# Attention and recurrence computed at points inside the projections, with VectorE multiplying the recurrence's queries by their decays

### Which function is being tuned?

```python
def token_mixers(p, pc, b_gate, norm_g, rpb, cos, sin, rows, need_ctx):
    ...
    y_m, yc_m = mlstm_group(qm, km, vm, om, gm, qmc, kmc, vmc, omc, gmc, b_gate, norm_g, cos, sin, need_ctx)
    y_n, yc_n = neighborhood_attention(qn, kn, vn, qnc, knc, vnc, rpb, rows, need_ctx)
    y = jnp.concatenate([y_m, y_n], axis=-1)
...
def mlstm_scan(q, k, v, log_i, log_f, state):
    ...
        s = jnp.einsum('bhtd,bhsd->bhts', qc, kc) * w_intra
        num = w_prev[..., None] * jnp.einsum('bhtd,bhde->bhte', qc, C) + jnp.einsum('bhts,bhse->bhte', s, vc)
        qn = w_prev * jnp.einsum('bhtd,bhd->bht', qc, n) + jnp.sum(s, axis=-1)
        h = num / jnp.maximum(jnp.abs(qn), jnp.exp(-m_t))[..., None]
...
def neighborhood_attention(q, k, v, qc, kc, vc, rpb, rows, need_ctx):
    ...
        p = jax.nn.softmax(s, axis=-1).astype(v.dtype)
        ...
        return jnp.einsum('bhqrk,bhrkd->bhqd', p_loc, v_r) + jnp.einsum('bhqc,bhcd->bhqd', p_ctx, vch)
```

### Which lines change?

- The stages `mlstm` and `na_attention` are gone. Each projection slot has four points, two within its units (`middle`) and two after them (`after`), 56 points in a layer. At each point every engine runs `mixer_point`: attention units from point 14 on, the recurrence's states at points 38 to 42, its eight units from point 44 to 52, and the first half of the head norms at 49 to 53. The second half ends after the last projection.
- The slots are put in the order: attention's queries, keys and values for half of the heads, the same for the other half, then the recurrence's keys, values, queries and output gates.
- `weigh_queries` moves from GpSimd to VectorE, as one instruction for each unit in place of two for each head pair. GpSimd's triangle masks are one instruction for two heads.
- The modulation's ring has three tiles, not five; ten late tiles are multiplied out ahead of the points, the others at points 14 to 37.
- A unit's matmuls for tokens all come before those for the context, whose accumulator is one bank and no longer two. Attention's values are multiplied for each unit, not for each head pair. The output gate is computed with tanh in place of sigmoid.

The core of the diff: TensorE's projections, its recurrence outputs and its points; VectorE's products and its points and the loop over them; GpSimd's part. ScalarE's and SyncE's parts follow the same points and are cut.

```diff
-MOD_RING = 5
+MOD_RING = 3
...
+        NA_FIRST, KEYS_TURN, STATES, UNITS_FROM = 14, (35, 36, 37), (38, 39, 41, 42), 44
...
+                elif s == 12:
+                    sp.wait_ge(rows_out, 32 * (l + 1))
+                    sp.wait_ge(nO, NA0[l + 1])
+                    load_weights(l, 0)
+                    load_weights(l, 1)
+                    load_query_weights(l, 0)
+                    load_weights(l, 2)
+                    load_query_weights(l, 1)
+                    load_weights(l, 3)
...
+            def project(rhs_x, rhs_c=None, normed=None, after=None, middle=None):
+
+                r = wait_slot()
+                for f in range(2):
+                    wait_acc()
+                    for k in range(8):
+                        if normed is not None and f == 0:
+                            pe.wait_ge(h_ready, normed + k + 1)
+                        mm = pe.matmul(acc(w.unit), slot_cols(r, k, f * P, P), rhs_x(k), start=k == 0, stop=k == 7)
+                        if k == (3 if rhs_c is None else 5) and middle is not None:
+                            middle(f)
+                    if rhs_c is not None:
+                        wait_ctx()
+                        for k in range(8):
+                            mm = pe.matmul(acc_ctx(w.unit), slot_cols(r, k, f * P, P), rhs_c(k), start=k == 0, stop=k == 7)
+                    mm.then_inc(half_done, 1)
+                    w.unit += 1
+                    if after is not None:
+                        after(f)
...
+            def unit_outputs(l, u):
+
+                p, tl, _, _ = unit_parts(l, u)
+                pe.wait_ge(qs_ready, 8 * l + u + 1)
+                if u:
+                    pe.wait_ge(num_read, 8 * l + u)
+                opened = False
+                for n, t in enumerate(tl):
+                    for d in range(2):
+                        if has_state(t, d):
+                            for i in range(2):
+                                hp = slice(64 * i, 64 * i + 64)
+                                pe.matmul(out_cols(i, 2 * n + d), QW[u % 4][hp, d, n * P:(n + 1) * P], state(p, t, d)[hp, :],
+                                          start=not opened, stop=False, skip_group_check=True)
+                            opened = True
+                for i in range(2):
+                    pe.wait_ge(p_ready, 16 * l + 2 * u + i + 1)
                     for n, t in enumerate(tl):
+                        for d in range(2):
+                            mm = pe.matmul(out_cols(i, 2 * n + d), WB[u % 4][:, i, d, n * P:(n + 1) * P], VM[:, t, 2 * p + i, :],
+                                           start=False, stop=True, skip_group_check=True)
+                mm.then_inc(pv_done, 1)
...
+            def mixer_point(l, pt):
+
+                k, n, u = pt - NA_FIRST, len(na_units(l)), pt - UNITS_FROM
+                if pt in (11, 12):
+                    value_turn(l, pt - 11, 0)
+                    value_turn(l, pt - 11, 1)
+                if pt == 13:
+                    gates_turn(l)
+                if pt in (23, 25):
+                    pe.wait_ge(nY, NA0[l] + k - 3)
+                    value_turn(l, (pt - 19) // 2, 0)
+                if rotation(pt) is not None:
+                    if rotation(pt) < 4:
+                        pe.wait_ge(nY, NA0[l] + min(k - 3, n))
+                    rope(l, rotation(pt))
+                if k % 2 == 0 and 4 <= k <= n + 2:
+                    if pt in (24, 26):
+                        pe.wait_ge(kv_copied, 11 * l + (pt - 20) // 2 * 2 + 2)
+                    if rotation(pt - 1) is not None:
+                        pe.wait_ge(rope_done, 8 * l + rotation(pt - 1) + 1)
+                    na_values(l, k - 4)
+                    na_values(l, k - 3)
+                if 0 <= k - 2 < n:
+                    na_turn(l, k - 2)
+                if 0 <= k < n:
+                    na_scores(l, k)
+                if pt in (23, 25):
+                    value_turn(l, (pt - 19) // 2, 1)
+                if pt in KEYS_TURN:
+                    key_turn(l, pt - KEYS_TURN[0])
+                if pt in STATES:
+                    state_parts(l, STATES.index(pt))
+                if 1 <= u <= 8:
+                    unit_outputs(l, u - 1)
+                if 0 <= u < 8:
+                    unit_scores(l, u)
...
+                for s in range(14):
+                    def middle(f, s=s):
+                        mixer_point(l, 4 * s + 2 * f)
+
+                    def after(f, s=s):
+                        mixer_point(l, 4 * s + 2 * f + 1)
+
+                    if s in (8, 9, 12, 13):
+                        project_tokens(lambda k, t: H[:, k, t * P:(t + 1) * P], ctx_on or s < 10, after, middle)
+                    else:
+                        need_c = ctx_on or s not in (0, 3, 10, 11)
+                        project(xq, cq if need_c else None, 16 * l if s == 0 else None, after, middle)
                     if s == 0:
                         gates(l)
-                for s in range(6):
...
+                turn_y([lambda t, i=i: HS[:, i, t, :] for i in range(4)], ctx_on,
+                       lambda i: pe.wait_ge(hs_ready, 2 * l + i // 2 + 1))
                 for p in range(2):
                     pe.wait_ge(acc_free[p], w.unit // 2)
-                mlstm(l)
-
                 pe.wait_ge(num_read, 8 * l + 8)
-                na_attention(l)
-                pe.wait_ge(hs_ready, l + 1)
...
+            def unit_weights(l, u):
+
+                p, tl, n, t0 = unit_parts(l, u)
+                for i in range(2):
+                    x = WB[u % 4][:, i, :, 0:n]
+                    dve.wait_ge(w_exp, 16 * l + 2 * u + i + 1)
+                    dve.wait_ge(s_ready, 8 * l + u + 1)
+                    dve.tensor_tensor(x, x, bank(3 + i, n).unsqueeze(1).to_broadcast([P, 2, n]), ALU.mult)\
+                       .then_inc(p_ready, 1)
+
+            def weigh_queries(l, u):
+
+                p, tl, n, t0 = unit_parts(l, u)
+                dve.wait_ge(qw_in[u % 4], loaded(l, u))
+                dve.wait_ge(rope_done, 8 * l + 4 + p + 1)
+                x = QW[u % 4][:, :, 0:n]
+                dve.tensor_tensor(x, x, QM[:, p, t0:t0 + n].unsqueeze(1).to_broadcast([P, 2, n]), ALU.mult).then_inc(qs_ready, 1)
...
+            def late_modulation(pt):
+
+                if pt == NA_FIRST:
+                    dve.wait_ge(gates_T, 1)
+                done = 10 + sum(rotation(x) is None for x in range(NA_FIRST, pt))
+                if pt in (36, 37):
+                    ring_tiles(0, done + pt - 36, 2, mod_junk[1])
+                elif pt < 36 and rotation(pt) is None:
+                    ring_tiles(0, done, 1, mod_junk[1])
+
+            def mixer_point(l, pt):
+
+                k, n, u = pt - NA_FIRST, len(na_units(l)), pt - UNITS_FROM
+                if 0 <= k < n:
+                    na_extremes(l, k)
+                if 1 <= k <= n:
+                    na_normalise(l, k - 1)
+                if rotation(pt) is not None:
+                    rope(l, rotation(pt))
+                if l == 0 and pt < 38:
+                    late_modulation(pt)
+                if pt == 28:
+                    dve.wait_ge(kv_turned, 11 * l + 8)
+                    dve.memset(VM[:, :, :, HD:HD + 1], 1.0).then_inc(vm_ones, 1)
+                if pt in STATES:
+                    carry_states(l, STATES.index(pt))
+                if 1 <= u <= 8:
+                    unit_finish(l, u - 1)
+                if 0 <= u < 8:
+                    weigh_queries(l, u)
+                    unit_weights(l, u)
+                if pt in (49, 52):
+                    ln_center(l, (pt - 49) // 3)
+                if pt in (51, 53):
+                    ln_variance(l, (pt - 51) // 2)
+                if pt == 53:
+                    ln_scale(l, 0)
+                    ln_gate(l, 0)
...
                 if ctx_on:
-                    ring_tiles(0, 0, MOD_TILES - MOD_FIRST)
-                    read_modulation(0, MOD_FIRST, MOD_TILES)
-                dve.memset(VM[:, :, :, HD:HD + 1], 1.0).then_inc(vm_ones, 1)
-                skip(14, 28)
-                rope(l)
-                dve.wait_ge(gates_Ts, l + 1)
-                for p in range(4):
-                    carry_states(l, p)
-                mlstm(l)
-                na_attention(l)
-                skip(0, 4)
-                dve.wait_ge(nY, NV0[l + 1])
+                    ring_tiles(0, 6, 4, mod_junk[0])
+                for pt in range(NA_FIRST, 56):
+                    mixer_point(l, pt)
+                    if ctx_on and pt == 37:
+                        read_modulation(0, MOD_FIRST, MOD_TILES)
+                ln_scale(l, 1)
+                ln_gate(l, 1)
+                skip(14, 32)
+                dve.wait_ge(nY, NA0[l + 1])
...
+                def add_triangles(u):
+
+                    p, tl, n, t0 = unit_parts(l, u)
+                    pool.wait_ge(w_in[u % 4], loaded(l, u))
+                    for d in range(2):
```

(205 more changed lines are left out.)

760 lines of the change are left out of this document (302 added, 458 removed).

### What does the profiler show before the change?

How to read it: one execution, slowest core, us unless ns; L and a number is a source line. 1 busy time by engine, 2 the same in 40 slices (tenths; PEclk the granted TensorE clock), 3 DMA queues, 4 the chain that set the end, 5 groups by cost and what they waited for, 6 DMA issues and landing times. The chain is left out here.

```text
span 3587.3 us, 38162 instructions
## 1 busy us (share of the span) xinstructions
PE 3414.6 (95%) x14824; PEld 2468.4 (69%) x14824; DVE 1931.6 (54%) x3428; ACT 690.2 (19%) x1456; POOL 959.6 (27%) x768
## 2 busy tenths in 40 slices
PE   5999979999999999988999999999999999999999
PEld 4567955555555556766788874788886545688887
DVE  5841386767665531177655466754535345665542
ACT  2111352101001111143211115111101113311110
POOL 0102313223333100133344410344431010134442
PEclk9999679999999999969999999999999999999999
DMA  5432311233331111231222221122222221022222
GB/s 234 137 108 74 112 39 42 99 115 114 115 104 58 65 59 52 65 100 46 73 83 89 88 82 65 64 94 83 84 92 94 76 79 40 13 71 94 83 86 91
DMA packets 56915, 301.58 MB, mean 84 GB/s; under 512 B 6720, under 2 KB 6848, under 8 KB 30624
## 3 DMA queue, kind: packets, MB, share of 16 engines
q1 hardware_dynamic: 45216, 260.87, 21.6%
q0 software_dynamic: 6528, 18.75, 1.7%
q10 hardware_dynamic: 4992, 19.53, 1.5%
HBM read 294.27 MB, written 2.88 MB: 83 GB/s over the span
## 5 line engine op out<-in xcount | busy, mean ns | idle before, releaser
L627 PE MATMUL psum<-H,ring 128*128 128x512 f32 x1312 | 618.0, 599 | 13.4 <-ACT H L1301 11.5
L652 PE MATMUL psum<-big,scratch 128*128 128x256 f32 (+1 forms) x2240 | 605.6, 426 | 0.0
L2411 POOL TENSOR_TENSOR scratch<-ring 128x512 f32<-128x512 f32 (+1 forms) x148 | 187.4, 1266 | 1526.0 <-PE psum L652 1203.1
L652 PEld LDWEIGHTS psum<-big,scratch 128*128 128x128 f32 x2240 | 425.6, 190 | 163.7
L652 PE MATMUL psum<-H,scratch 128*128 128x256 f32 (+1 forms) x1856 | 435.8, 389 | 4.0 <-ACT cb L1230 2.4
L652 PE MATMUL psum<-big,ring 128*128 128x256 f32 (+1 forms) x1520 | 405.6, 419 | 13.7 <-DVE big L1907 4.9
L627 PEld LDWEIGHTS psum<-H,ring 128*128 128x128 f32 x1312 | 249.8, 192 | 222.3 <-issue 205.2
L652 PEld LDWEIGHTS psum<-H,scratch 128*128 128x128 f32 x1856 | 350.6, 190 | 74.2 <-ACT cb L1230 8.2
L652 PE MATMUL psum<-H,ring 128*128 128x256 f32 (+1 forms) x1408 | 376.3, 412 | 9.6 <-ACT H L1301 4.2
L652 PEld LDWEIGHTS psum<-big,ring 128*128 128x128 f32 x1520 | 288.3, 190 | 116.6 <-DVE big L1907 6.5
L652 PEld LDWEIGHTS psum<-H,ring 128*128 128x128 f32 x1408 | 273.2, 195 | 85.4 <-issue 9.8
(11 more groups left out here) (351 smaller groups left out, 4217.9 us busy)
## 6 DMA issues: line engine op xcount, KB each, us to landing
ring<-in_wall SPq DMA_DIRECT2D x202, 1024.0 KB, 5.0
big<-in_wada SPq DMA_DIRECT2D x48, 512.0 KB, 3.6
big<-in_wada POOLq DMA_DIRECT2D x32, 512.0 KB, 4.8
big<-in_wada ACTq DMA_DIRECT2D x4, 2048.0 KB, 19.9
scratch<-in_rpb ACTq DMA_DIRECT2D x16, 512.0 KB, 4.0
H<-negd SPq DMA_DIRECT2D x5, 768.0 KB, 9.9
X<-in_xin SPq DMA_DIRECT2D x4, 768.0 KB, 12.0
H<-negd SPq DMA_DIRECT2D x5, 512.0 KB, 8.4
```

Of the source, the lines that this page charges most:

```text
L627: mm = pe.matmul(bank(b), lhsT, rhs_x(k0 + k), start=first, stop=last)
L652: mm = pe.matmul(fast_bank(st, q, b), lhsT, rhs(k), start=start and k == 0, stop=k == kt - 1, skip_group_check=True)
L2411: pool.tensor_tensor(s1, a21, a22, ALU.add).then_inc(combo_own, 1)
```

### What were the times without the change?

| what | before |
|---|---|
| time, median of 3 (range) | 3594.4 us (3594.09 to 3594.87) |
| profiled execution | 3589.44 us, span 3587.3 us |
| PE busy, of the span | 3414.6 us (95%) |
| DVE busy | 1931.6 us (54%) |
| POOL busy | 959.6 us (27%) |
| ACT busy | 690.2 us (19%) |
| mean granted TensorE clock | 0.965 |

### Did it help?

The kernel now needs 3.0% less time.

The changed kernel takes 3485.11 us at the median, against 3594.24 us before on the same chip. The ratio of the undisturbed runs is 0.9698, with a 95% interval of 0.9679 to 0.9717: about 109 us, or 3.0%, faster. One of the four runs of the change took 5044.29 us at a granted clock of 0.656 over the whole span, against 0.984 to 0.987 in the three others (3482.68 to 3485.20 us); it is left out of the ratio.

A forecast was written before the change was run, and what follows sets the result against it. TensorE was taken to bound the projections, busy 313.1 of 314 us at full clock. At most 131 us go; less about 8, 12 and some 8, about 103 remain: 3594 - 103 is about 3491 us, range 3462 to 3540.

The forecast's parts named there:

- What remains is busy time times granted clock: Recurrence and attention stages, both layers: of 314 us, TensorE's full-clock work of 183 us must remain, so at most 131 go.
- Tails, 12 us: After the last projection, where the second half of the head norms still ends: 12 us off the gain for two tails.
- Waits and clock inside the projections, 8 us: Mixed stretches: some 8 us off the gain where short recurrence matmuls lower the clock or a point awaits another engine.
- Extra matmuls of the values, 8 us: Attention on TensorE: about 8 us off the gain for the extra small matmuls of its values.
- The three deductions: Taken off the 131 us: about 8 for attention's values, 12 for tails, some 8 for lower clock or waits; about 103 left.
- VectorE keeps up: Layer 0's points: an attention unit costs VectorE at most 4.4 us, against 5.6 of projection and at most 3.4 of attention on TensorE.
- layer 1's shorter points might bind: Layer 1: VectorE's chain from a unit's outputs to the next unit's weights may bind, widening the range upward.
- GpSimd loses the queries: Recurrence: the queries' product leaves GpSimd for VectorE, costing VectorE about 0.95 us a unit in layer 0.
- The way to a slower kernel: Clock about half through a fifth of some 590 us mixed work: about 118 us more, 3609 us; slower by over 0.2%: 0.05.

### Why was the prediction right?

The main cause of the measured gain is that the work of recurrence and attention now stands between full-width projections, where it neither leaves TensorE idle nor pulls its granted clock down. From the first projection matmul to the first transpose of the output, both layers together became 112.4 us shorter: 49.2 us of idle time went, and TensorE's busy time fell by 63.2 us as the granted clock rose from 0.90 and 0.92 to 1.00.

- **What remains is busy time times granted clock.** The forecast took the 314 us of the four stages before, kept 183 us as the work at full clock, and so allowed at most 131 us. Measured in the spans: 106.3 us. (The windows that it read reach 14 us past the first transposes of the output; cut there, the same multiplication allows 129.) In one group of the recurrence's 65-column matmuls TensorE was busy for 0.23 us a matmul before, at a clock of 0.53, and for 0.12 in the changed kernel, at 1.00. With the recurrence put back behind the last projection the kernel took 3593.95 us; filling that stage with matmuls whose product is thrown away, some 116 us of work, added only 27.5 us, and its 65-column matmuls went from 418 to 275 ns. So the lower clock belonged to the stage and not to the matmuls, which is what the multiplication assumes.
- **Tails, 12 us.** The second half of the head norms does still end after the last projection. TensorE waits 8.1 us for it in both layers (for ScalarE's copies it waits 3.1 us, and waited 2.9 before), and behind the gap its clock is 0.50 for 8 us in layer 0 and 0.54 for 10.5 us in layer 1. The size was about right: 4.8 us of waits before the first transposes of the two layers and the 6.1 us that the kernel lost between layer 0's transposes and layer 1, 10.9 in all. That the clock falls in the gap and the next stage begins with it was not in the forecast.
- **Waits and clock inside the projections, 8 us.** Too much: the waits there are 4.1 us, all in layer 0, and the clock is 1.00 in both layers.
- **Extra matmuls of the values, 8 us.** Too much for the values: in layer 0 they are 160 instructions more and take 19.8 us, against 21.3 us before at the attention's lower clock of 0.82, which at full clock would be 17.5; about 2 us in layer 0. But TensorE's busy time fell by 63.2 us where the multiplication allowed 72, so some 9 us of work came on top in all. That this nears the 8 forecast is partly luck; where the rest of it comes from was not looked into. The three deductions came to 28 us where 25 were taken (131 less 106.3), and the 3491 us forecast were 6 above the 3485.11 measured.
- **VectorE keeps up.** It does. The forecast said that the queries' product would cost it about 0.95 us a unit in layer 0; its two groups there have means of 0.96 and 1.26 us, and TensorE waited 0.5 us for it in all. That layer 1's shorter points might bind did not happen: its window has 4.1 us of idle time, and 3.8 of it are the head norms' wait after the last projection.
- **GpSimd loses the queries.** True and without effect: with the product back on GpSimd the kernel took 3482.15 us, which the intervals don't tell from 3485.11.
- **The way to a slower kernel**, a clock at half through a fifth of the mixed stretches, did not come: the two windows, 799 us together, have a mean granted clock of 1.00. (The 590 us of work that this rival took as mixed counted some 230 us for layer 1's projections; they last 287, which would have made it about 9 us dearer.)

What stays open is how the gain divides between attention and recurrence. With the recurrence alone put behind the last projection the kernel was 109 us slower than the change, and with most of the attention alone run in one bunch between two projections 107 us, twice the gain together. The bare stages of the changed kernel are thus not those of before: units have one set of score banks where there were two, and behind the projections TensorE waited 30.0 us for VectorE's product of the queries and 34.2 us for head norms that before ran beside the attention. How much each of these adds was not measured; a kernel with the buffers of before at the new places was not tried. Nor were the modulation's new order, the single context bank or tanh for the output gate undone singly. But ahead of the recurrence before, TensorE was idle for only 2.9 us of the two layers' projections, so almost all of the 112.4 us came out of the recurrence and attention stages.

### What carries over to other kernels?

When stages with different limits follow one another, look for the one in which TensorE is full at full clock, and put the others' small matmuls between its own. This trace agrees with the Trainium skill's page "Perfetto Trace Analysis", section "Optimization Strategy", which says that kernels whose bound changes over time may gain by interleaving those regimes: here 3.0%.

Estimate what such a move can give from busy time times granted clock of the stages, stage by stage; the mean clock of the kernel before, 0.965, hides two stages at about 0.5. A cover also pays for simpler buffers: in layer 0 the recurrence's units with single banks took about 11 us each when bare, against 9 with two sets before, and under the projections TensorE waited 0.5 us for all of them together. That the single banks are what makes them slower bare is not shown, as VectorE's new product stands in the same chain.

### What did the runs show of the hardware?

A product of VectorE and one of GpSimd stretch each other. From the timeline of the changed kernel (columns: start, us, engine, line, operation, tiles, count), the head norms of layer 0 beside GpSimd's combinations:

```profile
483.16 1.28 POOL L2514 TENSOR_TENSOR scratch<-ring 128x512 f32<-128x512 f32 x1
...
484.39 1.28 POOL L2516 TENSOR_TENSOR scratch<-scratch,ring 128x512 f32<-128x512 f32 x1
484.51 2.77 DVE L2164 TENSOR_TENSOR big<-big,small 128x1536 f32<-128x1536 f32 x1
485.75 2.67 POOL L2518 TENSOR_TENSOR scratch<-ring,scratch 128x512 f32<-128x512 f32 x1
...
488.83 1.75 DVE L2169 TENSOR_REDUCE small<-big 128x24 f32<-128x1536 f32 x1 [1.55 <-ACT big L1425]
```

VectorE's product of 1536 elements took 2.77 us here and 1.76 us where GpSimd was still (L2176, 495.12 us); GpSimd's 512-element product took 2.67 us here and 1.26 us at 480.39, where it began first and a 384-element product of VectorE, begun 0.15 us behind it, took 1.53 us against a mean of 0.74. In the rows above, VectorE's product is longer by about what was left of GpSimd's instruction when it began, and GpSimd's by about what was left of VectorE's: they look like two that take turns, not two that share. The Trainium skill's page "SBUF — State Buffer", section "Who interferes with whom", says that a VectorE instruction with two SBUF inputs contends with a GpSimd one that reads SBUF, and that the order of issue decides which of them blocks; this trace agrees: each time the later one lost, 1.0 and 1.4 us in the rows above. It is why the choice between the two engines for the queries' product was not free of risk, though it made no difference in the time.
